# All 33 input projections first, as three products of rounded parts: a change to a two-block kernel on one Trainium2 core

## The chip, the cores and the metric

The kernel runs on one core of a Trainium2 chip. The core has TensorE (PE in the profile; its weight loads are PEld), VectorE (DVE), ScalarE (ACT), GpSimd (POOL) and SyncE (SP), which issues transfers. The metric is the device time of one execution in microseconds; lower is better. A profiled execution gives, beside its time, the span from its first to its last instruction.

## The reference

Two blocks run one after the other on `x` of 1024 positions by 1024 channels, all in float32. The change lies in the mixers of the first block:

```python
p = h @ w_in[l]                        # h: 1024 x 1024, w_in: 1024 x 4224 (33 columns of 128)
y_rwkv = rwkv7_group(p[..., :RWKV_COLS], ...)
y_sb = stick_breaking_group(p[..., RWKV_COLS:], ...)
y = jnp.concatenate([y_rwkv, y_sb], axis=-1) @ w_out[l]
x = x + gate[:, None, :] * y
# rwkv7_group, 8 heads of 64: shift, decay, then a recurrence over 1024 positions
state = state * w_t + sa[..., None] * b_t + v_t[..., None] * k_t     # sa = state . (-kk_t)
y_t = einsum('bhij,bhj->bhi', state, r_t)
# ... group norm, bonus term, times silu(g)
# stick_breaking_group, 8 heads of 64, strictly causal:
z = q k^T / 8; log_1m = where(mask, log_sigmoid(-z), 0)
attn = where(mask, exp(log_sigmoid(z) + reversed_cumsum(log_1m) - log_1m), 0); o = attn @ v
# ... rmsnorm per head, times silu(g)
```

The second block (an HGRN2 mixer and a convolutional feed-forward network) follows; the change leaves its arithmetic as it is.

## The kernel before

The program is a row of stages, each with one function per engine. The stage in question is `mixers_*`, which stands between the prologue (`prologue_*`, which makes the modulated and normalised `hT`, 1024 channels by 1024 positions) and the output product (`out_*`). All engines meet at its end (`phase_done`).

**The order.** The work of the mixers is written as streams of steps (`chain_steps`, `prep_steps`, `stick_steps`, `modulation_steps`). `scheduled` merges them into one list, `order1`, at build time: it holds a cost in microseconds per engine and step (`model1`), the "lanes" that steps share, the five PSUM banks of the ring `R` and the four slots of the weight ring `W`, and each time takes, of the steps that could start by the time TensorE is free, the one whose stream has most work left behind it. A `need` step holds a stream until another stream's `done`. Every engine then issues its part of the steps in this one order, so an engine that waits in a step holds up all steps behind it on that engine.

**The streams.** Heads come in pairs, `ht` from 0 to 3.
- `prep_steps`: the projections of the low-rank columns `IN_Z` and, per pair, of r, k, v; the token shift (two VectorE passes over a 128x1024 tile); the low-rank products, the key norm and the scaling by decays.
- `chain_steps`: per pair, two halves of four chunks of 128 positions. For a half, the inverse of a triangular matrix by doubling (`inv`, `lvl`, `lvl2`, `lvl3`, on 128x128 blocks, four at a time), then the recurrence over its chunks (`c1`, `c2`, `c3`, each waiting for the one before). After two halves, norm and gate (`ysum` to `rmix`), the gate being a projection. All of it is one stream: a half's inverse starts after the recurrence of the half before.
- `stick_steps`: per pair, the projections of q, k, v, then 12 items (a block of 128 queries by up to 512 keys). An item is scores (`s1`), a softplus on ScalarE, a reversed scan on VectorE (`sw`), transposes (`s2`) and the product with v (`s3`). Then norm, gate projection, `smix`.
- `modulation_steps`: 32 small products with the modulation weights of later stages, each with a transfer of 512 or 1024 KB of weights before it.

A projection takes a 512 KB column of `w_in` and for each of two halves of 512 positions accumulates eight float32 matmuls (`part` is the first four):

```python
for k in range(0, 4) if kind == "part" else range(4, KT):
    i = mm(t, R.ap(n), W.ap(("in", ct))[:, tile_cols(k)], hT[:, k, bank_cols(g)], k == 0, k == KT - 1)
```

ScalarE copies the bank to the tile that needs it (`raw`, `sq`, `sk`, `sv`), or makes a sigmoid of it that VectorE multiplies back (`gate`). GpSimd fills `tb` and `ttb` with identities ahead of each inverse and issues the transfers of the finished mixer outputs to DRAM. SyncE issues the weight transfers in the order of the ring.

The feed-forward network of the same kernel already makes its products from rounded parts: ScalarE copies a weight tile into a `float32r` tile (`wp`), VectorE subtracts it from the original for the rest, and each product is high x low, low x high and high x high, in one bank.

Of the kernel before, what the change touches and what calls it, by code (L numbers as in the profile page):

```python
# [16 lines left out]
P = 128  # L17
# [150 lines left out]
def scheduled(streams, model, banks, ring, urgent, weights=lambda step: (None, 0, False), slots=1, load=0.0):  # L168
# [10 lines left out]
    free = dict.fromkeys(("PE", "ACT", "DVE", "POOL"), 0.0)  # L179
# [82 lines left out]
def build(nc, x, cols, fconst, iconst, lora_w, ctx, w_ada, w_in, w_out, w_ada2, w_hg, w_hgo, w_up, w_down, out):  # L262
    with ExitStack() as stack:
# [41 lines left out]

        mix_dram = nc.dram_tensor("mix_kept", [KT, P, SEQ], F32).ap()
# [42 lines left out]
        def mod_source(b, k, half):  # L349
# [6 lines left out]
        hT = sb("hT1", [P, KT, SEQ], st=s1)  # L356
        lora = sb("lora", [P, 4 * P], st=s1)
        raw = sb("raw", [P, SEQ + 1], st=s1)
        TILES = ("zt", "v", "mneg", "tmp", "r0", "r1", "k0", "k1", "a0", "a1", "kk0", "kk1", "vt0", "vt1",
                 "bo0", "bo1", "ktok", "btok", "yt", "sq", "sk", "sv", "svt")  # L360
        T = {n: sb(f"tile_{n}", [P, SEQ], st=s1) for n in TILES}
        zbuf = [[sb(f"z{h}{i}", [P, BANK], st=s1) for i in range(2)] for h in range(2)]
        attn_t = [sb(f"attn_t{h}", [P, BANK], st=s1) for h in range(2)]
        lt, mt, rb, rk, tb, ttb, ub = ([sb(f"{n}{h}", [P, BANK], st=s1) for h in range(2)]
                                       for n in ("lt", "mt", "rb", "rk", "tb", "ttb", "ub"))
# [3 lines left out]
        in_chunk = sb("in_chunk", [P, SEQ], BF16, st=s1)  # L369
# [9 lines left out]
        rstd_set, xs_set, turned, h_dve, h_act = (sem(n) for n in ("rstd_set", "xs_set", "turned", "h_dve", "h_act"))  # L379
        ic_set = sem("ic_set")  # L380
        ada_tiles = [T[n] for n in ("zt", "v", "mneg", "tmp", "ktok", "btok", "yt", "sq", "sk", "sv", "svt")] + [raw[:, 1:SEQ + 1]]
# [35 lines left out]

        def prologue_pool(g):
# [4 lines left out]
            for b in (*lt, *mt, *rb, *rk):  # L423
                g.e.memset(b, 0.0).then_inc(cells_set, 1)
# [4 lines left out]
        def prologue_scalar(a):  # L429
# [6 lines left out]
            for g in range(NB):  # L436
# [9 lines left out]
                a.e.activation(cells_of, cells_of, ACT.Exp, scale=-0.5).then_inc(rstd_set, 1)  # L446
                a.wait_ge(rstd_set, g + 1)
# [3 lines left out]
            for u in range(1, NB * KT, 2):  # L451
                g, k = divmod(u, KT)
                a.wait_ge(turned, u + 1)
                a.e.activation(hT[:, k, bank_cols(g)], bank[1 + u % 7], ACT.Identity, scale=gain1[:, k:k + 1],
                               bias=mod1[:, k:k + 1]).then_inc(h_act, 1)

# [26 lines left out]
        def prologue_vector(v):  # L483
# [15 lines left out]
            v.wait_ge(mod1_out, 3)  # L499
            for u in range(0, NB * KT, 2):  # L500
                g, k = divmod(u, KT)
                v.wait_ge(turned, u + 1)
                v.e.tensor_scalar(hT[:, k, bank_cols(g)], bank[1 + u % 7], gain1[:, k:k + 1], mod1[:, k:k + 1],
                                  ALU.mult, ALU.add).then_inc(h_dve, 1)
            v.mark(v.e.memset(raw[:, 0:1], 0.0))
# [11 lines left out]

        def prep_steps():
            for t in range(NB):
                yield from halves("proj", IN_Z, t)  # L520
            yield ("tanh",)
            for ht in range(4):
                if ht >= 2:
                    yield ("need", ("chain", ht - 2))
                for ct in (IN_R, IN_K, IN_V):
                    for t in range(NB):
                        yield from halves("proj", ct + ht, t)
# [6 lines left out]
                yield ("kmix", ht)  # L534
                yield ("rsum", ht)
# [6 lines left out]
        def chain_steps():  # L542
            for ht in range(4):
                yield ("need", ("prep", ht))
                for g in range(NB):
                    yield ("ktok", ht, g)
                for g in range(NB):
                    yield ("btok", ht, g)
                for hf in range(2):
                    yield ("inv", ht, hf, 0)  # L550
# [10 lines left out]
                    for h in range(2):  # L561
                        yield ("lvl3", ht, hf, h)
                    for i in range(4):
                        for kind in ("c1", "c2", "c3"):
                            yield (kind, ht, hf, i)
                yield ("done", ("chain", ht))
                yield ("ysum", ht)
                yield ("ysq", ht)
                yield ("ynorm", ht)
                for t in range(NB):  # L570
                    yield from halves("gate", IN_G + ht, t)
# [2038 lines left out]
```

## Time and profile before

| | us |
|---|---|
| median of 3 runs (3422.33 to 3428.26) | 3423.33 |
| the profiled execution: time | 3428.4 |
| the profiled execution: span | 3426.6 |
| prologue, until the first projection | 47.6 |
| mixers, until the last projection's end | 1265.4 |
| all after the mixers | 2113.6 |
| TensorE busy over the span | 2941.2 (86%) |
| VectorE busy over the span | 1710.4 (50%) |

Busy times are the union of an engine's instructions. Matmuls overlap, so the mean of one is longer than the step from one to the next. A float32 matmul of the program is two MATMUL records in the trace, a `float32r` one is one record. The granted clock (PEclk) is a share of full speed, where 1.0 is 2.4 GHz and 0.5 is 1.2 GHz.

### The profile page before, as it was taken

How to read it: one execution, taken by the hardware profiler on the slowest of the kernel's cores; microseconds unless marked ns; L12 is line 12 of the kernel's file. 1: busy time of each engine (PE TensorE's matmuls, PEld its weight loads, DVE VectorE, ACT ScalarE, POOL GpSimd, SP SyncE). 2: the span in 40 equal slices, each digit the busy share in tenths (PEclk: the TensorE clock that was granted, in tenths of full speed). 3: DMA queues.
4: the chain of work that ended last, by engine and by line, in shares of the span. 5: the costliest groups of instructions: out<-in, count | busy, mean ns of one | idle time of the engine just before them, and what ended most of it. 6: DMA issues, size and time to landing. Idle time of an engine off the chain costs nothing.

```text
span 3426.6 us, 36883 instructions
## 1 busy us (share of the span) xinstructions
PE 2941.2 (86%) x15412; PEld 2123.9 (62%) x15412; DVE 1710.4 (50%) x2651; ACT 1066.8 (31%) x1704; POOL 54.3 (2%) x107
## 2 busy tenths in 40 slices
PE   6988899899889887938879789787796899999995
PEld 3345646754665663436757668666544788888884
DVE  1254724841673562243643634526313576676675
ACT  3223323331442341243433424425213212222212
POOL 0000000000000000000000000000000000000000
PEclk9989999899899997968989889899798899999997
DMA  5224210001001003010001010010111111111101
GB/s 199 84 101 141 75 37 25 1 25 37 1 1 37 7 1 153 38 48 25 20 25 37 19 37 26 13 49 20 69 54 37 43 37 56 56 37 56 56 31 49
DMA packets 43797, 159.86 MB, mean 47 GB/s; under 512 B 4848, under 2 KB 5232, under 8 KB 43632
## 3 DMA queue, kind: packets, MB, share of 16 engines
q1 hardware_dynamic: 40464, 145.97, 12.2%
q0 software_dynamic: 3168, 11.54, 0.8%
q8 instruction: 122, 2.00, 0.2%
q14 instruction: 43, 0.35, 0.0%
HBM read 141.76 MB, written 15.73 MB: 46 GB/s over the span
## 4 chain that ended last, share of the span: by engine, by line
PE 77%; DVE 11%; ACT 6%; issue 3%; DMA 2%; SPq 1%; POOLq 0%; DVEq 0%; POOL 0%; ACTq 0%
PE bank L341 75%; PE bank L903 1%; DVE z L1119 1%; DMA w<-w_ada 1%; DVE states_hi L2038 1%; DVE w_r L1938 1%; PE bank L1749 1%; DVE X L1908 1%; DVE z L1126 0%; DMA raw<-w_ada 0%; DVE ot L1931 0%; DMA ow<-w_out 0%; ACT L334 0%; DMA ht<-mix_kept 0%; ACT z L1298 0%
## 5 line engine op out<-in xcount | busy, mean ns | idle before, releaser
L341 PE MATMUL bank<-hT,w 128*128 128x512 f32 x1056 | 467.0, 598 | 5.5 <-DMA w<-w_in 3.8
L341 PE MATMUL bank<-X_r,wp 128*128 128x512 f32 x1408 | 435.2, 390 | 0.0
L341 PEld LDWEIGHTS bank<-hT,w 128*128 128x128 f32 x1056 | 198.9, 192 | 247.9 <-issue 238.9
L341 PEld LDWEIGHTS bank<-X_r,wp 128*128 128x128 f32 x1408 | 265.6, 189 | 55.5
L341 PE MATMUL bank<-h_low,wh 128*128 128x512 f32 x640 | 262.7, 410 | 23.9 <-DVE w_r L1938 23.9
L341 PE MATMUL bank<-hT_low,wp 128*128 128x512 f32 x704 | 275.6, 391 | 6.9 <-DVE hT_low L2414 6.9
L341 PE MATMUL bank<-h_high_r,w_r 128*128 128x512 f32 x640 | 255.1, 399 | 0.0
L341 PE MATMUL bank<-h_high_r,wh 128*128 128x512 f32 x640 | 254.5, 398 | 0.0
L341 PE MATMUL bank<-wd,fa 128*128 128x512 f32 x1056 | 244.8, 393 | 10.2 <-issue 9.0
L341 PEld LDWEIGHTS bank<-wd,fa 128*128 128x128 f32 x1056 | 200.1, 190 | 53.2 <-issue 9.4
L1410 DVE TENSOR_TENSOR prod<-bank,rows 128x512 f32<-128x512 f32 x208 | 142.5, 685 | 180.0 <-PE bank L341 180.0
L341 PEld LDWEIGHTS bank<-h_low,wh 128*128 128x128 f32 x640 | 124.0, 194 | 53.8 <-DVE w_r L1938 28.3
L341 PEld LDWEIGHTS bank<-hT_low,wp 128*128 128x128 f32 x704 | 132.8, 189 | 35.0 <-DVE hT_low L2414 7.3
L341 PEld LDWEIGHTS bank<-h_high_r,wh 128*128 128x128 f32 x640 | 123.6, 193 | 27.6
L341 PEld LDWEIGHTS bank<-h_high_r,w_r 128*128 128x128 f32 x640 | 124.3, 194 | 24.4 <-issue 0.7
L1412 DVE TENSOR_TENSOR h_high<-h_high,prod 128x512 f32<-128x512 f32 x192 | 132.9, 692 | 6.7
L2494 ACT ACTIVATE fraw<-bank 128x512 f32<-128x512 f32 x88 | 52.2, 594 | 226.5 <-PE bank L341 226.5
L1271 ACT ACTIVATE ub<-bank 128x512 f32<-128x512 f32 x96 | 56.7, 596 | 166.7 <-PE bank L341 166.7
L341 PE MATMUL bank<-tb,lt 128*128 128x128 f32 x768 | 104.7, 288 | 2.1 <-DVE tb L1045 1.1
L341 PE MATMUL bank<-ttb,ub 128*128 128x128 f32 x768 | 101.6, 276 | 3.6 <-ACT ub L1271 3.6
L1055 DVE COPY_PREDICATED tb<-ic,bank 128x512 f32<-128x512 int8 x80 | 58.4, 731 | 92.0 <-PE bank L341 91.9
L341 PEld LDWEIGHTS bank<-tb,lt 128*128 128x128 f32 x768 | 95.6, 199 | 12.4 <-issue 5.7
(435 smaller groups left out, 4842.0 us busy)
## 6 DMA issues: line engine op xcount, KB each, us to landing
w<-w_ada SPq DMA_DIRECT2D x60, 512.0 KB, 4.6
w<-w_up SPq DMA_DIRECT2D x44, 512.0 KB, 3.8
w<-w_hg SPq DMA_DIRECT2D x40, 512.0 KB, 3.7
w<-w_in SPq DMA_DIRECT2D x33, 512.0 KB, 4.0
w<-w_down SPq DMA_DIRECT2D x22, 512.0 KB, 3.7
mixT<-mix_kept SPq DMA_DIRECT2D x8, 512.0 KB, 7.3
X<-x SPq DMA_DIRECT2D x8, 512.0 KB, 13.0
x_kept<-X POOLq DMA_DIRECT2D x8, 512.0 KB, 2.9
```

What stands on the lines that cost most here:

```text
L341: return t.e.matmul(o, lhsT, rhs, start=start, stop=stop, skip_group_check=True)
L903: i = t.e.transpose(R.ap(n + h)[:, tile_cols(j)], zbuf[h][b % 2][:, tile_cols(j)], C["ident"])
L1055: v.e.copy_predicated(quad(tb[h]), rep(M[f"low{m}"]), quad(R.ap(n))).then_inc(R.empty(n), 1)
L1119: written[h] = v.mark(v.e.tensor_tensor_scan(back, one.broadcast_to([P, width]), back, first, ALU.mult, ALU.add))
L1271: a.e.activation(ub[h], R.ap(n), ACT.Copy).then_inc(R.empty(n), 1)
L1410: v.e.tensor_tensor(prod[g], Q.ap(n), gate_row[:, bank_cols(g)], ALU.mult).then_inc(Q.empty(n), 1)
L1412: v.e.tensor_tensor(X[:, t, bank_cols(g)], X[:, t, bank_cols(g)], prod[g], ALU.add).then_inc(x_sum, 1)
L1749: i = t.e.transpose(Q.ap(n)[:, tile_cols(j)], src[:, tile_cols(c)], C["ident"])
L1908: i = v.e.tensor_tensor_scan(b[:, at:at + CTX][:, ::way], chunk_start, lf[:, at:at + CTX][:, ::way], 0.0, ALU.mult, ALU.add)
L1938: v.e.tensor_tensor(split_low(key), W.ap(key), split_high(key).bitcast(F32), ALU.subtract).then_inc(w2_low, 1)
L2038: i = v.e.scalar_tensor_tensor(out=to, in0=at[:, c, :], scalar=dec[part][:, GROUP * g + c:GROUP * g + c + 1], in1=Q.ap(n + odd)[:, tile_co ...
L2494: a.e.activation(fraw[:, 1 + g * BANK:1 + (g + 1) * BANK], Q.ap(n), ACT.Copy).then_inc(Q.empty(n), 1)
```

## The change

All 33 projections are made first, in the order `AHEAD`, from rounded parts, and 29 of them are kept in DRAM (`ahead_dram`, 512 KB each) until a stream reads them back.

- Prologue: `hT` is no longer kept whole. Each of its 16 blocks is made in a staging tile, rounded by ScalarE into `h1_high`, and VectorE subtracts for `h1_low`. The fills of `lt`, `mt`, `rb`, `rk` leave the prologue.
- A new stream `split_steps` splits each weight column (`ws`: ScalarE copy, VectorE subtract, up to two columns ahead), and `ahead_steps` makes the 29 kept projections (`keep`); `prep_steps` makes the four of the first pair (`proj`). ScalarE copies or takes the sigmoid, VectorE multiplies for the gates, GpSimd issues the transfer to DRAM.
- `inverse_steps`, `chain_steps`, `y_steps` and `prep_steps` are now four streams; `mt`, `rb`, `rk`, `ttb`, `yt` and `raw` come in pairs, so that the inverse of a half may run while the half before is in its recurrence. All but `prep_steps` begin after the last projection (`all_ahead`).
- New `back` steps on SyncE's queue bring kept tiles back. The rounded `h1` tiles lie in the memory of the inverse's and the attention's tiles, so the `back` transfers and GpSimd's 14 fills of `lt`, `mt`, `rb`, `rk` wait for the last projection.
- Elsewhere some semaphores are merged and some waits on an engine's own result become `settle`.

```diff
+            for at in (u - 1, u):                               # prologue, ScalarE
+                a.e.activation(h1_high[:, at % KT, bank_cols(g)], h1_whole(at), ACT.Copy).then_inc(h_high, 1)
...
+            v.e.tensor_tensor(h1_low[:, k, bank_cols(g)], h1_whole(at), h1_high[:, k, bank_cols(g)].bitcast(F32),
+                              ALU.subtract).then_inc(h_low, 1)
...
+        def split_steps():
+            for i, ct in enumerate(AHEAD):
+                if i >= 2:
+                    yield ("need", ("used", AHEAD[i - 2]))
+                yield ("ws", ct)
+                yield ("done", ("ws", ct))
+        def ahead_steps():
+            for ct in KEPT:
+                yield ("need", ("ws", ct))
+                for t in range(NB):
+                    yield from halves("keep", ct, t)
+                yield ("done", ("used", ct))
...
-        def chain_steps():
+        def inverse_steps():
+            yield from all_ahead()
             for ht in range(4):
                 yield ("need", ("prep", ht))
                 for hf in range(2):
+                    at = 2 * ht + hf
+                    if at >= 2:
+                        yield ("need", ("c", at - 2))
                     yield ("inv", ht, hf, 0)
...
+        def chain_steps():
+            yield from all_ahead()
...
+                for hf in range(2):
+                    yield ("need", ("inverse", 2 * ht + hf))
                     for i in range(4):
                         for kind in ("c1", "c2", "c3"):
                             yield (kind, ht, hf, i)
+                    yield ("done", ("c", 2 * ht + hf))
...
-        order1 = scheduled([chain_steps(), prep_steps(), stick_steps(), modulation_steps()], model1, BANKS1, 5,
+        order1 = scheduled([inverse_steps(), chain_steps(), y_steps(), split_steps(), prep_steps(), ahead_steps(), stick_steps(), modulation_steps()], model1, BANKS1, 5,
...
-                        i = mm(t, R.ap(n), W.ap(("in", ct))[:, tile_cols(k)], hT[:, k, bank_cols(g)], k == 0, k == KT - 1)
+                        high, low = h1_high[:, k, bank_cols(g)], h1_low[:, k, bank_cols(g)]
+                        mm(t, R.ap(n), w[:, tile_cols(k)], low, k == 0, False)
+                        mm(t, R.ap(n), rest[:, tile_cols(k)], high, False, False)
+                        i = mm(t, R.ap(n), w[:, tile_cols(k)], high, False, k == KT - 1)
...
+                if kind == "keep" and step[2] == NB - 1:        # GpSimd
+                    i = KEPT.index(step[1])
+                    for t in range(NB):
+                        g.wait_ge(*r_out1("keep", step[1], t))
+                    g.e.dma_start(ahead_dram[i], ahead_out[i % 2]).then_inc(ahead_kept[i % 2], 16)
...
+                    if ht == 0 and hf == 0:
+                        g.wait_ge(*last_ahead)
+                        for i, kept in enumerate(ahead_kept):
+                            g.wait_ge(kept, 16 * len(KEPT[i::2]))
+                        for b in (*lt, *mt[0], *rb[0], *rk[0], *mt[1], *rb[1], *rk[1]):
+                            g.e.memset(b, 0.0).then_inc(cells_set, 1)
```

## Rows read from the trace of the kernel before

**Rows 1.** The page: TensorE's busy share in 40 equal slices, in tenths

```profile
PE   6988899899889887938879789787796899999995
```

**Rows 2.** Stretches: us, busy (records) of PE, PEld, DVE, ACT, POOL; clock; DMA; GB/s

```profile
0.00:47.60 47.60, 19.37 (x132) 11.47 (x133) 7.62 (x18) 27.28 (x41) 7.87 (x25) 0.96 0.89 346
47.60:1313.00 1265.40, 1142.89 (x6176) 721.69 (x6176) 619.97 (x1088) 414.80 (x776) 21.10 (x35) 0.93 0.12 40
1313.00:3426.60 2113.60, 1778.97 (x9105) 1390.70 (x9104) 1082.78 (x1546) 624.68 (x887) 25.33 (x47) 0.90 0.13 44
```

**Rows 3.** The mixers' stretch, instructions on hT alone (the projections)

```profile
47.60:1313.00 1265.40, 466.68 (x1056) 198.90 (x1056) 0.00 (x0) 0.00 (x0) 0.93 0.12 40
```

**Rows 4.** The chain of work that ended last, within the mixers' stretch, by line

```profile
by line: PE bank L341 73.2%; issue 4.8%; PE bank L903 3.0%; DVE z L1119 2.3%; DMA w<-w_ada 2.0%; DVE z L1126 1.3%; ACT z L1298 0.9%; DMA w<-w_in 0.9%; PE bank L755 0.9%; DVE z L1109 0.8%; ACT z L1295 0.8%; ACT z L1301 0.7%; DVE ttb L1049 0.
```

**Rows 5.** Timeline of TensorE: float32 projections, then two triples of rounded products (28 triples apart)

```profile
59.72 36.21 PE L341 MATMUL bank<-hT,w 128*128 128x512 f32 x84
...
2699.67 0.62 PE L341 MATMUL bank<-X_r,wp 128*128 128x512 f32 x2
...
2718.71 0.62 PE L341 MATMUL bank<-X_r,wp 128*128 128x512 f32 x2
```

**Rows 6.** Timeline where the prologue meets the mixers

```profile
41.70 5.84 DVE L503 TENSOR_SCALAR hT<-bank,small 128x512 f32<-128x512 f32 x8
...
47.45 0.70 DVE L508 CAST ic<-tile_vt 128x1024 int8<-128x1024 int32 x1
...
47.63 27.70 PE L341 MATMUL bank<-hT,w 128*128 128x512 f32 x64 [0.92 <-DVE hT L503]
```

**Rows 7.** Groups that split in the feed-forward stage: ScalarE and VectorE, median in ns

```profile
L2468 ACT ACTIVATE wp<-w x44: 1039/1043/1058, 2603.1 to 3342.5; 128x1024 fp32r<-128x1024 f32 x44
L2402 DVE TENSOR_TENSOR wp<-w,wp x44: 1217/1225/1226, 2604.3 to 3349.8; 128x1024 fp32r<-128x1024 f32 x44
...
L2486 ACT ACTIVATE X_r<-prod 128x512 fp32r<-128x512 f32 x16 | 10.1, 630 | 24.8 <-DVE prod L2412 24.8
...
L2414 DVE TENSOR_TENSOR hT_low<-prod,X_r x16: 691/692/693, 2611.1 to 2647.5; 128x512 fp32r<-128x512 f32 x16
```

**Rows 8.** GpSimd's groups: identity copies, transfer issues, fills

```profile
L1348 POOL COPY ttb<-fc 128x512 f32<-128x512 f32 x16 | 10.4, 652 | 146.6 <-PE bank L341 146.6
...
L424 POOL MEMSET lt<- 128x512 f32 x2 | 1.0, 524 | 0.0
```

**Rows 9.** Transfers: KB each, median us from issue to landing

```profile
w<-w_in SPq DMA_DIRECT2D x33, 512.0 KB, 4.0
...
mix_kept<-tile_yt POOLq DMA_DIRECT2D x4, 512.0 KB, 2.9
```

**Rows 10.** Four stretches of the mixers that hold next to no projection

```profile
342.00:428.00 86.00, 74.49 (x571) 58.18 (x568) 64.40 (x103) 26.10 (x49) 0.00 (x0) 0.92 0.22 77
600.00:685.00 85.00, 73.37 (x576) 62.76 (x576) 68.23 (x123) 32.64 (x69) 1.78 (x3) 0.88 0.00 1
857.00:942.00 85.00, 72.20 (x503) 57.71 (x502) 58.86 (x118) 35.04 (x74) 2.55 (x4) 0.84 0.00 1
1118.00:1210.00 92.00, 80.29 (x624) 66.78 (x623) 57.43 (x120) 34.52 (x81) 2.34 (x4) 0.91 0.02 7
```

**Rows 11.** A recurrence, the inverse after it, and a second recurrence

```profile
600.00:632.00 32.00, 26.15 (x162) 20.13 (x164) 25.00 (x48) 12.51 (x28) 1.78 (x3) 0.73 0.00 1
632.00:685.00 53.00, 47.22 (x418) 42.63 (x416) 43.23 (x76) 20.13 (x42) 0.00 (x0) 0.97 0.01 1
910.00:942.00 32.00, 24.81 (x167) 19.61 (x167) 24.06 (x51) 12.66 (x29) 1.94 (x3) 0.73 0.00 1
```

**Rows 12.** The attention's scans, two to an item: first and last of those four stretches; the last pair

```profile
342.00:428.00 86.00, 7.80 (x7) 0.92 0.22 77
...
1118.00:1210.00 92.00, 9.28 (x12) 0.91 0.02 7
1124.00:1282.00 158.00, 20.07 (x23) 0.90 0.01 4
```

More of the change, by code:

```diff
@@ L525, in prep_steps @@
                 for ct in (IN_R, IN_K, IN_V):
-                    for t in range(NB):
-                        yield from halves("proj", ct + ht, t)
+                    if ht:
+                        yield ("need", ("used", ct + ht))
+                        yield ("back", ct + ht)
+                        yield ("shift", ct + ht)
+                    else:
+                        yield from projected(ct)
                 for which in range(2):
@@ L565, in chain_steps, with y_steps @@
                             yield (kind, ht, hf, i)
+                    yield ("done", ("c", 2 * ht + hf))
                 yield ("done", ("chain", ht))
+        def y_steps():
+            yield from all_ahead()
+            for ht in range(4):
+                yield ("back", IN_G + ht)
+                yield ("need", ("chain", ht))
                 yield ("ysum", ht)
@@ L569, in chain_steps @@
                 yield ("ynorm", ht)
-                for t in range(NB):
-                    yield from halves("gate", IN_G + ht, t)
                 yield ("rmix", ht)
+                yield ("done", ("rmix", ht))
         STICK = [(qb, kc) for qb in range(TT) for kc in range(qb // 4, -1, -1)]
@@ L581, in stick_steps @@
         def stick_steps():
+            yield from all_ahead()
             for ht in range(4):
-                for ct in (SB_Q, SB_K, SB_V):
-                    for t in range(NB):
-                        yield from halves("proj", ct + ht, t)
+                if ht == 0:
+                    yield ("back", SB_Q)
+                    yield ("back", SB_K)
+                yield ("back", SB_V + ht)
                 for g in range(NB):
@@ L599, in stick_steps @@
                 yield ("onorm", ht)
-                for t in range(NB):
-                    yield from halves("gate", SB_G + ht, t)
                 yield ("smix", ht)
@@ L629, in model1 @@
                 return {
[L630 removed]
+                    "s1": lambda: (["stick", "z", item, ("from", SB_K + step[1])], [("PE", 0.1 + 0.86 * width), ("ACT", 0.9 + 2.7 * width)]),
                     "sw": lambda: (["z", item], [[("DVE", 0.5 + 1.2 * width)], [("DVE", 0.3 + 2.3 * width)],
@@ L637, in model1 @@
             heads = [("head", 0), ("head", 1)]
+            slot = ("slot", (2 * step[1] + step[2]) % 2) if kind in ("inv", "lvl3", "c1", "c2", "c3") else None
             return {
```

441 lines of the change are left out of this document (270 added, 171 removed).

## The prediction, made before the changed kernel ran

> **What bounds the kernel now.** I read the page first, then the time by stretches, the chain of waits within the mixers, the groups, and last the timeline where stages meet. The slices show TensorE busy at 80 to 90% nearly everywhere [rows 1], so I ask which stage the change touches and what ends its waits. The mixers run from 47.6 to 1313.0; the 2113.6 us after them keep their work [rows 2]. In those 1265.4 us TensorE is busy 1142.9, or 90%, and VectorE 620.0, or 49% [rows 2]. Within that stretch the chain of waits lies on TensorE for more than three quarters; the next entries are single per cents of attention steps and weight transfers [rows 4]. The reader should see a stage bound by TensorE's work with VectorE far behind, in which projections make up 466.7 us [rows 3].
>
> That average hides two kinds of time. Where there are almost no projections, four stretches of 348 us together, TensorE is busy 300.4 us (86%) and VectorE 248.9 (72%, up to 80% from 600 to 685) [rows 10]. There both engines are near their limit. These stretches matter, because after the change everything behind the projections looks like them. Within one of them the recurrence of a half (600 to 632) has TensorE busy 26.2 of 32 us at a granted clock of 0.73, the inverse after it 47.2 of 53 at 0.97 [rows 11].
>
> **The prologue's end.** Before, both engines make the 16 blocks of h from 41.70 on and the first projection starts at 47.63 [rows 6]. After, VectorE makes eight of them (5.84 us [rows 6]) and subtracts 16 times at 0.692 [rows 7], 11.1 us. ScalarE's share is no longer: as many blocks and 16 roundings at 0.630 [rows 7], 10.1. So VectorE is done at 41.7 + 16.9 = 58.6, half a microsecond more for the first hand-over; behind it in its order stand three integer casts (two of 0.70 [rows 6], the third, an eighth of that size, estimated at 0.2), then the rest of the first weight column at 1.225 [rows 7]. First product at about **62: +14.4 us**. From below it could be +9 (the first products need half of h alone, if its order let it go), from above +20 (each hand-over between the two engines exposed). The eight fills that leave GpSimd cost nothing now: they ran in the prologue, while transfers were awaited.
>
> **The projections.** Before, 84 records take 36.21 us, 0.431 each, two to a matmul: 0.862 [rows 5]. A triple of rounded products of the same shape takes 0.680: 28 of them lie between 2699.67 and 2718.71 [rows 5]. 33 columns x 2 halves x 8 = 528, so 359.0 us instead of 466.7 (455 at the pace of the timeline, the rest in stretches at a lower clock): **-107.7 us of TensorE's work**. The Trainium skill, "FP8 and Floating Point Precision", section "TensorE Precision Notes", says that a true float32 product takes four passes and a reduced one reads truncated values; three single passes for four would make 0.647 a triple and 341 us. The rows give 0.680, and the sum goes by them.
>
> What must hide behind these products: per column of 10.9 us, ScalarE rounds the weights (1.043) and VectorE subtracts (1.225) [rows 7], and two columns may be split ahead; ScalarE's two copies, at 0.63 each like its roundings, leave its share at 2.3 of 10.9. The incoming column lands in 4.0 us and the kept tile's transfer in 2.9 [rows 9]; each has two buffers or more. So the splitting costs nothing. If that cover failed, with each split in front of its own products, it would be 33 x 2.3 = 76 us.
>
> Beside the projections TensorE makes the first pair's low-rank products, sums and transposes, about 9 us, estimated from counts at 0.43 for a 128x512 float32 record [rows 5] (20 records), and 4 us of hand-overs between banks: phase end at 62 + 359 + 9 + 4 = **434**.
>
> **The turn.** Nothing of the inverse or the attention starts before the last projection. GpSimd waits for the last kept tile (2.9 [rows 9]), fills eight buffers before the first triangular tile may be written and six more behind them (14 x 0.524 = 7.3), then copies four identities at 0.652 [rows 8]: 12.8 us until the second step of the inverse can run on VectorE. Behind that wait, in VectorE's order, stand the first attention items and the modulation sums. Meanwhile SyncE brings back q and k (4.0 each [rows 9]) and TensorE has modulation products until its banks fill. Bounds 4 and 14; I take **10**, nearer to GpSimd's chain since nothing covers a VectorE that waits. The rest begins at 444.
>
> **The rest.** Three readings of the same rows.
> - By subtraction: 1265.4 - 466.7 = 798.7 us of the stage were not projections [rows 2, 3]; 9 + 4 of them now lie in the first phase: 786. In a recurrence 26.2 us of TensorE's time at clock 0.73 would be 19.7 at 0.97 [rows 11]; 12.3 of 32 us are thus open, 98 for eight halves, if each ran under another half's inverse, which the split streams allow. VectorE is 78% busy in that stretch too, so I take half: 737.
> - By VectorE: 620.0 less 25 for the first pair, 11 for 16 gate products (0.69 each, as its other 512-wide passes [rows 7]) and 4 for the shift of the low-rank tile and early modulation sums leaves 580. At the 80% of the densest stretch (68.2 of 85 [rows 10]) that is 725.
> - By records: 6176 - 1056 = 5120 on TensorE were not projections [rows 2, 3]; less 36 in the first phase, 5084. At the densest stretch's 576 in 85 us [rows 10]: 750.
> I take **735**. Lower end: TensorE without a gap, its busy time apart from projections, 676.2 - 13 = 663. Upper end: the pace of 857 to 942, 503 in 85 us: 859.
>
> The other edits: the waits that become `settle` order the same instructions, and the semaphores that merge count the same events. The `back` transfers stand on SyncE before later weights; a late one delays the modulation weights behind it, and those products fill gaps only. The gates no longer need a product when a mixer ends; that gain lies in the subtraction.
>
> **Sum.** The stage ends at 444 + 735 = 1179 instead of 1313: -134 us. From the profiled execution's 3428.4 that is 3294. That execution lies 5 us (0.15%) over the median of the runs; about 0.2% is what a measurement of this kernel tells from no change, so I leave it.
>
> **The rivals.**
> - *No denser than before* (18 in 100). If the overlap of inverse and recurrence gains nothing, since VectorE is already at 72% where projections are absent, the rest runs at the mean of the four stretches, 2274 records [rows 10], less 22 of projections that fall there, in 348 us: 6.47 per us, 786 us, so 3345. For it: both engines are dense there. Against it: the recurrences' low clock [rows 11].
> - *Denser* (10): no gaps on TensorE, 663 us, so 3222. Against it: VectorE would need 580/663 = 87%.
> - *The attention's chain sets the end* (5). Its 48 items follow each other and now begin at 444. The four stretches hold 39 scans (7 in the first, 12 in the last [rows 12]), 17.8 us an item: 857 us, end at 1301, and the norm behind it: about 3417, no change. From 18.1 an item on it is a loss. Against it: the last pair took 23 scans in 158 us, 13.7 an item [rows 12], once the other streams left it room.
> - *Slower: the rest runs as the recurrences did* (5). The projections are dense work that keeps TensorE's clock up (0.97 beside 0.73 [rows 11]). With them all in front, the rest is short products that wait for VectorE and ScalarE. Were all of it at the recurrences' pace, 162 records in 32 us or 5.1 per us, it would be about 1000 us, end at 1444, so 3559. It decides from below 5084/869 = 5.85 records per us. For it: that pace occurs twice [rows 11]. Against it: the slowest whole stretch made 5.92. The Trainium skill, "TensorE: Matmul & The Clock Gate", section "Loop structure matters more than you think", warns of just this: matmuls that wait between short bursts let the clock drop to half. The trace agrees in kind, with 0.73 where records are sparse.
> - *The splits are not hidden* (2): +76, so 3370. The feed-forward stage, with the same splits, keeps its pace [rows 5].
>
> **How the numbers follow.** The forecast, with the rest between 680 and 770, has 60 in 100 and by itself means 3239 to 3329. The range takes in the second rival, the unhidden splits and half of the third: 3225 to 3390, about 82 in 100. Faster by over 0.2%: 60 + 18 + 10 + 2 and 1 of the attention's 5, 91; slower: 5 and 2 of those, 7; within 0.2%: 2.
>
> **What would show it.** In the trace after: first projection near 62; 1584 rounded products in about 370 us with TensorE over 95% busy at a clock near 1.0; no more than 15 us without attention or inverse behind them; then TensorE near 88% and VectorE near 79% busy to the end of the stage at about 1179, at a clock over 0.9. The forecast is wrong if the rest keeps stretches at 0.73, if VectorE passes 85% (then it is the bound) or stays under 70% (then waits in the common order are), or if the 2113.6 us behind the stage change.

## The result and the profile after

The changed kernel takes 3464.82 us (median; 3463.22 to 3466.25), the kernel before on the same chips 3425.8 (3422.33 to 3428.26): a ratio of 1.0115, 95% interval 1.0097 to 1.0132. It is 1.2% **slower**; the forecast was 3294, faster with 91 in 100. The profiled execution after took 3466.25 us, 172 more than forecast.

The page of the changed kernel, its slices of TensorE's busy time and granted clock (answering to [rows 1]):

```profile
PE   6989898998988745947878879788786899999995
...
PEclk8999999998989855978989989899798899999998
```

There is a dip in slices 14 to 16 (about 1126 to 1386 us) that the kernel before does not have: the end of the mixers. The changed kernel by stretches: projections, turn, recurrences with attention, attention alone, the stages behind (answering to [rows 2]; columns as there):

```profile
61.00:553.00 492.00, 435.45 (x1820) 320.94 (x1820) 117.82 (x131) 102.43 (x133) 15.09 (x29) 0.94 0.34 114
553.00:571.00 18.00, 9.30 (x68) 6.05 (x68) 2.75 (x4) 3.81 (x10) 9.72 (x19) 0.72 0.86 314
571.00:1186.00 615.00, 550.45 (x4419) 459.30 (x4420) 448.52 (x816) 250.31 (x498) 21.52 (x33) 0.92 0.07 24
1186.00:1351.00 165.00, 83.74 (x390) 47.93 (x388) 88.27 (x170) 78.46 (x158) 1.06 (x2) 0.60 0.09 32
1351.00:3464.00 2113.00, 1780.14 (x9104) 1391.32 (x9104) 1082.20 (x1546) 622.80 (x885) 25.27 (x47) 0.90 0.12 44
```

Against the forecast, by which the stage ends at 1179. In the changed kernel I count its end at 1351, about 21 us before the next stage's first product, as 1313 lies before that product in the kernel before:

| term | forecast | after | miss |
|---|---|---|---|
| first product | 62 | 60.9 | -1 |
| projections and what runs beside them | 372 | 492 | +120 |
| turn | 10 | 18 | +8 |
| the rest | 735 | 780 | +45 |
| stages behind | 2113.6 | 2113 | 0 |

The whole miss lies in three terms, most of it in two. These lean on each other: what the first phase did not finish or took in besides changes what is left for the rest, as e9 below shows.

**The first phase** is not TensorE at its peak: it is busy 435 of 492 us at a clock of 0.94. The changed kernel's list of waits for 61 to 553 (waiting tile, releaser; us in total, times, longest):

```profile
DVE w_r L1097 <- ACT w L1350: 67.1, 17, 24.5
...
PEld bank L342 <- DVE w_r L1097: 43.1, 18, 3.7
PE bank L342 <- DVE w_r L1097: 29.8, 16, 2.9
...
PE bank L342 <- issue: 21.5, 6, 6.9
...
ACT w L1350 <- DMA w<-w_in: 8.7, 9, 2.0
```

TensorE waits for the weights' low part (`w_r`) 16 times, VectorE for the rounding on ScalarE, and ScalarE hardly ever for the transfer. Six more holes, 21.5 us together, end with a modulation product, which the list puts down to no engine ("issue"); the longest two end about 7 us after the issue of `w_ada` transfers, so a wait for those weights is likely there, but not shown. What ScalarE did meanwhile stands in the timeline of the changed kernel around one of the holes (start, us, engine, line, operation; in square brackets the engine's idle time before the row and what ended it):

```profile
256.68 0.39 PE L342 MATMUL bank<-h_high,w 128*128 128x512 f32 x1
257.00 1.06 PE L342 MATMUL bank<-w,cz 128*32 128x512 f32 x8
257.11 0.60 ACT L1362 ACTIVATE ahead<-bank 128x512 f32<-128x512 f32 x1 [4.89 <-PE bank L342]
257.60 1.05 ACT L1414 ACTIVATE tile_v<-tile_tmp 128x1024 f32<-128x1024 f32 x1
258.54 1.05 ACT L1350 ACTIVATE w<-w 128x1024 fp32r<-128x1024 f32 x1
259.62 1.22 DVE L1097 TENSOR_TENSOR w_r<-w,w 128x1024 fp32r<-128x1024 f32 x1 [0.80 <-ACT w L1350]
260.29 1.06 ACT L1350 ACTIVATE w<-w 128x1024 fp32r<-128x1024 f32 x1 [0.70 <-DMA w<-w_in]
260.90 0.50 PE L342 MATMUL bank<-h_low,w 128*128 128x512 f32 x1 [2.84 <-DVE w_r L1097]
```

ScalarE sat idle for 4.89 us before the copy at 257.11, with the next column's rounding (1.05 us) behind that copy in its order. The copy needs the last product of the column, so the rounding starts when TensorE has already run dry; one modulation product (1.06) is all that stands in the hole of 3.8 us. The column itself was no reason to wait: its transfer was issued at 241.66, and the median from issue to landing is 3.6 us in this phase. This is the shape of the rival "The splits are not hidden". The Trainium skill, "PSUM — Partial Sum Buffer", section "Engine vs sequencer instructions", calls the queues of ScalarE and VectorE strict FIFO; the trace agrees, with a rounding that could have run in those 4.89 us.

**The rest.** The attention's scans in the changed kernel (columns: us, VectorE's busy time in them with their count, clock, DMA, GB/s; answering to [rows 12]):

```profile
571.00:1186.00 615.00, 59.88 (x66) 0.92 0.07 24
1186.00:1336.00 150.00, 28.34 (x31) 0.60 0.10 35
```

When the last recurrence ends at 1186, 33 of the 48 items are done; the other 15 run alone, at 10.1 us each, with TensorE half idle and its clock at 0.60. Beside the other streams an item took 18.7 us. The changed kernel's timeline of VectorE shows why; one item's passes are L1262, L1272 (scan) and L1279:

```profile
703.78 1.28 DVE L1262 SCALAR_TENSOR_TENSOR z<-bank,z 128x512 f32<-128x512 f32 x2
704.97 2.45 DVE L1272 TENSOR_TENSOR_SCAN z<-small,z 128x512 f32<-128x512 f32 x2
707.34 0.70 DVE L1209 COPY_PREDICATED tb<-ic,bank 128x512 f32<-128x512 int8 x1
708.10 0.74 DVE L1212 COPY_PREDICATED ttb<-ic,bank 128x512 f32<-128x512 int8 x1
...
710.97 1.34 DVE L1199 COPY_PREDICATED rk<-ic,bank 128x512 f32<-128x512 int8 x2 [0.35 <-PE bank L342]
712.21 1.27 DVE L1279 TENSOR_TENSOR z<-bank,z 128x512 f32<-128x512 f32 x2
```

The subtraction could start at 707.3 and starts at 712.2: six passes of the inverse stand before it in the one common order, some of them waiting for TensorE. Over the 33 items beside the other streams the mean wait is 2.61 us from the end of the softplus on ScalarE to the first pass, 2.27 from there to the scan and 2.77 from the scan to the subtraction; alone it is 0.28, 0.19 and 0.04. That is 7.1 of the 8.6 us by which an item is slower beside the other streams. This is the rival "The attention's chain sets the end".

### The profile page after: what moved, and what is told of

It is laid out like the page before. It is cut to its first block, busy times and chain, and to the rows that moved or that the text cites. A ratio compares the mean times of both kernels' runs of the same rounds, so it can differ in the third digit from the quotient of the medians.

```text
span 3464.5 us, 38204 instructions
## 1 busy us (share of the span) xinstructions
PE 2885.7 (83%) x15940; PEld 2238.0 (65%) x15940; DVE 1759.5 (51%) x2701; ACT 1095.9 (32%) x1743; POOL 74.6 (2%) x142
## 4 chain that ended last, share of the span: by engine, by line
PE 61%; DVE 10%; ACT 6%; issue 5%; DMA 1%; SPq 0%; POOL 0%; POOLq 0%; DVEq 0%; ACTq 0%
PE bank L342 60%; DVE z L1272 1%; PE bank L1918 1%; DVE w_r L2107 1%; DVE states_hi L2207 1%; PE bank L1048 1%; DVE X L2077 1%; DMA ow<-w_out 0%; DVE ot L2100 0%; DVE z L1279 0%; ACT z L1452 0%; DVE prod L2580 0%; ACT L335 0%; ACT wh L2274 0%; DMA ht<-mix_kept 0%
## 5 line engine op out<-in xcount | busy, mean ns | idle before, releaser
L342 PE MATMUL bank<-h_low,wh 128*128 128x512 f32 x640 | 262.6, 410 | 23.9 <-DVE w_r L2107 23.9
L342 PE MATMUL bank<-h_low,w 128*128 128x512 f32 x528 | 217.5, 412 | 29.9 <-DVE w_r L1097 29.8
L342 PE MATMUL bank<-h_high,w_r 128*128 128x512 f32 x528 | 214.8, 407 | 0.0
L342 PE MATMUL bank<-h_high,w 128*128 128x512 f32 x528 | 213.6, 405 | 0.0
L342 PEld LDWEIGHTS bank<-h_low,w 128*128 128x128 f32 x528 | 103.6, 196 | 74.2 <-DVE w_r L1097 43.1
L342 PEld LDWEIGHTS bank<-h_high,w 128*128 128x128 f32 x528 | 103.7, 196 | 24.2
L342 PEld LDWEIGHTS bank<-h_high,w_r 128*128 128x128 f32 x528 | 103.6, 196 | 23.3
```

The lines of the kernel that those rows point to most:

```text
L342: return t.e.matmul(o, lhsT, rhs, start=start, stop=stop, skip_group_check=True)
```

## Theories

*Theory 1*: the holes of the first phase come from where the order puts the split (step `ws`). Rival: the weights' ring, or the modulation products let in between, take the time. *Theory 2*: the rest is set by the attention's chain, slowed because other streams' passes stand between its own on VectorE. Rival: the recurrences' work, or VectorE's and TensorE's total work, sets the pace.

## The experiments

All times are medians of device time. "Behind starts" is the first product of the next stage; in the kernel before that is 20.7 us after the mixers' end as the forecast counts it. "Item" is the mean time from one attention item's first VectorE pass to the next one's, over the items begun while recurrences run (before, b1 and b2: over the whole stage).

| kernel | us | last projection | item | recurrences end, items done | behind starts | from there to the end |
|---|---|---|---|---|---|---|
| before | 3425.8 | 1313 | 23.2 | 1256, 46 | 1333.7 | 2093 |
| after | 3464.8 | 552 | 18.7 | 1186, 33 | 1372.4 | 2092 |
| e1 splits first, all stages | 3406.6 | 436 | 23.4 | 1152, 30 | 1365.3 | 2040 |
| e9 splits first, mixers only | 3456.9 | 436 | 23.4 | 1151, 30 | 1365.3 | 2089 |
| e4 modulation late | 3511.8 | 518 | 23.9 | 1181, 27 | 1420.4 | 2093 |
| e5 float32 products | 3540.5 | 638 | 18.4 | 1261, 33 | 1445.9 | 2093 |
| e2 short inverse | 3381.8 | 556 | 20.9 | 944, 17 | 1284.9 | 2095 |
| e7 passes together | 3409.6 | 556 | 14.9 | 1268, 47 | 1320.6 | 2090 |
| e8 both edits | 3319.2 | 435 | 16.5 | 1249, 48 | 1280.0 | 2037 |
| e10 both, modulation later | 3343.9 | 447 | 16.9 | 1264, 48 | 1303.7 | 2038 |
| e11 both, short inverse | 3257.3 | 435 | 17.6 | 1076, 36 | 1218.0 | 2037 |
| e12 both, 32 items | 3248.8 | 442 | 18.7 | 1178, 32 | 1209.2 | 2038 |
| b1 before, splits first | 3373.2 | 1315 | 23.2 | 1258, 46 | 1335.0 | 2039 |
| b2 before, both edits | 3370.4 | 1310 | 22.7 | 1284, 48 | 1329.6 | 2041 |

**e1: the splits first.** In the function that merges the streams, a split is taken as soon as it can begin:

```diff
-heads.append((begin(step), urgent(...), k))
+heads.append((begin(step), -math.inf if step[0] == "ws" else urgent(...), k))
```

> One change to the changed kernel: the merging of the streams always takes a split of a weight column first when it can start, instead of by the work left behind it. Theory 1 (the order puts each split behind the products of the column before, so TensorE waits for it and modulation products are put into the holes): the first phase, 492 us in the changed kernel, loses its 56 us of gaps, the restarts at a low clock and some 20 modulation products: about 395 us, last projection near 455 instead of 552. Theory 2 (behind it the attention's chain sets the end, slowed by whatever runs beside it): the rest, 780 us, grows by the modulation products and the second pair's preparation that now fall into it, by 20 to 50, so the kernel takes 3390 to 3420. Rival to 2 (the attention's pace of 16.2 us an item is its own): the whole 97 us are gained, about 3368. Rival to 1 (the splits wait for weight transfers or for the two staging tiles): the first phase stays over 470.

3406.64 us, a ratio of 0.9938 (0.9921 to 0.9954) to the kernel before. The last projection ends 116 us earlier, and the first phase is what had been forecast. But the mixers end only 7 us earlier: an item now takes 23.4 us beside the recurrences, and 18 of 48 are left when these end. In this trace the three waits of an item are 4.1, 3.6 and 3.3 us beside the recurrences, longer than in the changed kernel. The other 52 us come from the stages behind, which I had not expected: the order of the stage behind the mixers has `ws` steps too. So the time lies in the expected 3390 to 3420 by luck; the rest grew by about 100 us, not by 20 to 50.

**e9: the same in the mixers alone**, whose splits are the ones with two fields:

```diff
-heads.append((begin(step), urgent(...), k))
+heads.append((begin(step), -math.inf if step[0] == "ws" and len(step) == 2 else urgent(...), k))
```

> The splits go first in the mixers' order alone, not in the later stage. If the gain of 51 us behind the mixers in the earlier experiment came from the later stage's own splits, it is gone here: 2113 us behind the mixers as in the changed kernel, and the time about 3455, 7 to 10 us under it. If it came from how the mixers end, it stays, and the time is about 3405.

3456.85 us, 1.0089 (1.0074 to 1.0104). The stages behind take 2089 us again, so the 52 us were their own. By stretches in e9: projections, turn, recurrences with attention, attention alone:

```profile
60.00:436.00 376.00, 374.71 (x1610) 298.99 (x1610) 62.89 (x64) 74.08 (x102) 15.06 (x28) 1.00 0.26 90
436.00:461.00 25.00, 13.54 (x51) 4.34 (x50) 5.36 (x12) 8.33 (x14) 9.35 (x19) 0.66 0.79 280
461.00:1151.00 690.00, 587.72 (x4574) 466.82 (x4574) 489.63 (x846) 253.04 (x491) 25.39 (x33) 0.90 0.15 52
1151.00:1343.70 192.70, 99.27 (x464) 56.92 (x462) 102.50 (x199) 91.28 (x186) 1.07 (x2) 0.58 0.08 28
```

TensorE is busy 374.7 of 376 us at a clock of 1.00. Theory 1 stands: with one edit of the order the splitting is hidden. The edit also moves most modulation products behind the phase (5 of 44 transfers of `w_ada` are left in it); e4 shows that this alone does not close the holes. And e9 shows that in this order the first phase decides almost nothing: 116 us gained there left 8 in the time. With the first phase as forecast, the rest takes 690 + 193 = 883 us, where 735 were forecast.

**e4: modulation products only after the last projection:**

```diff
 def modulation_steps():
+    yield from all_ahead()
     for b in range(1, len(MODS)):
```

> One change to the changed kernel: the modulation products may not start before the last projection. Theory 1 (the gaps of the first phase come from the place of the splits in the order): without anything to put into them the gaps stay, 2 to 3 us for every split or pair of splits that the products wait for, so that the first phase is still about 450 to 465 us (492 less the 30 of modulation products). Rival (the gaps come from the modulation products, which take two of four slots of the weight ring and their transfers): without them TensorE runs on, 375 for the products and 17 for the pairs' preparation, about 395. In both the modulation products go to the rest; the kernel takes 3460 to 3500 by theory 1, 3400 by the rival.

3511.79 us, 1.0243 (1.0223 to 1.0264). The first phase gets some 35 us shorter, 30 of them TensorE's busy time, and the holes stay: 405 of 457 us busy, and 49.8 of the 52 us of idle time are now 17 waits for `w_r` (below, the stretch and its line in the list of waits). They don't come from the modulation products, which had been filling some of them and had six of their own. The phase is as theory 1 expects (450 to 465); the time lies 12 us over the 3500 that I gave for it, and behind the phase an item takes 23.9 us.

```profile
61.00:518.00 457.00, 405.20 (x1615) 317.71 (x1613) 80.63 (x81) 90.38 (x122) 15.01 (x28) 0.94 0.19 69
...
PE bank L342 <- DVE w_r L1098: 49.8, 17, 5.3
```

**e5: one float32 product of the rounded parts for each three** (leaves out the low parts' products; the splits remain).

```diff
-mm(t, R.ap(n), w[:, tile_cols(k)], low, k == 0, False)
-mm(t, R.ap(n), rest[:, tile_cols(k)], high, False, False)
-i = mm(t, R.ap(n), w[:, tile_cols(k)], high, False, k == KT - 1)
+i = mm(t, R.ap(n), w[:, tile_cols(k)].bitcast(F32), high.bitcast(F32), k == 0, k == KT - 1)
```

> The changed kernel with one float32 product for each three rounded ones, of the rounded parts alone (the low parts are left out); rounding, splitting, keeping and order as they are. It tells what the products' form is worth in this order. If TensorE's products set the pace of the first phase: 528 x (0.862 - 0.70) = 85 us more, less what of the gaps a longer column hides; 3520 to 3550. If the splits or the transfers to memory set it: no change, 3465.

3540.45 us in one execution. The projections end 86 us later, the kernel 76 us later. So the form of the product did bring its gain; without it the new order, splits and all, would be some 115 us over the kernel before.

**e2: a short inverse** (five of its six doubling levels are left out; the lines that follow from it are not shown):

```diff
-LEVELS = (2, 4, 8, 16, 32)
+LEVELS = ()
```

> The changed kernel without five of the six doubling levels of the triangular inverse (LEVELS is empty; only the step from 64 to 128 is left), so its inverse is not one. That takes some 216 us of TensorE's and 130 us of VectorE's work out of the streams beside the attention, and nothing out of the attention. Theory 2 (the attention's chain sets the end and is slowed by what runs beside it): items that took 19 us beside the recurrence streams come down to 12 or 13, the rest from 780 to 570 to 640, the kernel takes 3250 to 3320. Rival (the chain's pace is its own): no change, 3465. Rival (the rest is bound by the sum of the work): the same fall as theory 2 at most, 3250; which of the two is told by the run with fewer attention items.

3381.77 us in one execution, over the 3250 to 3320 that I had expected by theory 2. The recurrences end 242 us earlier, with only 17 items done at 20.9 us each; I had expected 12 to 13. Less work of the streams in all does not make an item faster beside them: its waits are 4.6 us before the first pass, over 3 before the scan and 1.8 before the subtraction. That speaks against the rival of theory 2 and for a cause in the order itself.

**e7: an item's passes together.** While an item's scan or subtraction is next in its stream, nothing else is taken:

```diff
-t, _, k = min((h for h in heads if h[0] <= soonest), key=lambda h: h[1])
+held_up = [h for h in heads if lists[h[2]][at[h[2]]][0] == "sw" and lists[h[2]][at[h[2]]][-1]]
+t, _, k = min(held_up or (h for h in heads if h[0] <= soonest), key=lambda h: h[1])
```

> The order keeps an attention item's three VectorE passes together (no other stream's pass between them); nothing else changes. Theory A (the attention's chain sets the end of the rest, and its passes wait in VectorE's order behind passes of other streams, 2.3 to 2.8 us at each of three places): the waits from first pass to scan and from scan to subtraction fall from 2.27 and 2.77 to under 0.6 us, the item's period beside the other streams from 18.7 to about 15, the last scan from 1336 to about 1270, and the kernel to about 3400. Theory B (VectorE's or TensorE's total work sets the pace of the rest): the period stays near 18.7, the recurrences end no earlier, and the kernel stays at 3455 to 3475.

3409.61 us, 0.9954 (0.9939 to 0.9969): 55 us under the changed kernel, from the common order alone, with the same work on every engine. In e7's timeline of VectorE the three follow each other, and the inverse comes behind:

```profile
688.85 1.20 DVE L1273 TENSOR_TENSOR_SCAN z<-small,z 128x512 f32<-128x512 f32 x1
...
690.15 1.28 DVE L1280 TENSOR_TENSOR z<-bank,z 128x512 f32<-128x512 f32 x2
691.35 0.49 DVE L1283 COPY_PREDICATED z<-ic,small 128x128 f32<-128x128 int8 x2
691.75 0.73 DVE L1210 COPY_PREDICATED tb<-ic,bank 128x512 f32<-128x512 int8 x1
```

The two waits fall from 2.27 and 2.77 us to 0.23 and 0.04; the one before the first pass stays (3.28). The item falls from 18.7 to 14.9 us. The recurrences, which now give way, end 82 us later (1268 for 1186), and both chains end together. Theory 2 stands; its rival, by which the time would not move, falls.

**e8: both edits.**

> Splits of weights first in every stage's order, and an item's three passes together. If the two places are separate losses (the first phase's holes, and the attention's chain behind it), they add up: projections end near 436 instead of 552, last scan near 1245, the later stage some 50 us shorter as with the splits alone, kernel about 3325. If the attention's chain eats the early start again, as it did when the splits alone went first (last scan only 7 us earlier), it stays at 3390 to 3410.

3319.24 us (3317.64 to 3320.53), 0.9689 (0.9675 to 0.9704): the best version here that computes all, 3.1% under the kernel before. It is 146 us under the changed kernel, more than e1's 58 and e7's 55 together: with the passes kept together the shorter first phase brings the next stage forward by 41 us (1320.6 to 1280.0), and by 7 without. In e8: projections, turn, the rest; then the rest's first 85 us:

```profile
59.00:436.00 377.00, 374.76 (x1610) 298.62 (x1610) 62.93 (x64) 74.68 (x103) 15.06 (x28) 1.00 0.25 90
436.00:455.00 19.00, 10.45 (x38) 3.48 (x38) 2.13 (x5) 5.62 (x11) 9.35 (x19) 0.55 0.78 280
455.00:1250.00 795.00, 652.21 (x5045) 512.16 (x5042) 581.77 (x1046) 353.24 (x684) 22.84 (x34) 0.89 0.15 53
...
455.00:540.00 85.00, 52.03 (x278) 16.39 (x274) 48.44 (x98) 22.70 (x51) 0.00 (x0) 0.76 0.78 274
```

**b1 and b2: the kernel before with these edits** (splits first; both, as in the diffs above). Its mixers have no `ws` step.

> The kernel before with the splits of the later stage first in its order; its mixers split no weights and keep their order. If the gain belongs to the later stage, the mixers end at 1313 as before and the rest takes about 2062: 3375. If it needs the changed mixers, the time stays within 5 us of 3426.

> The kernel before with both edits of the order: splits of weights first (only its later stage has such steps) and an item's three passes together. Its mixers are bound by TensorE's work (90% busy) and its attention ends just behind its recurrences, so with theory A (the chain matters where it sets the end) the mixers end within 15 us of 1313 and the time is that of splits first alone, 3360 to 3390. If the passes kept together are worth as much here as in the changed kernel (56 us), it is about 3320, and nothing of the best time so far would be the change's own.

b1: 3373.18 us, 0.9845 (0.9828 to 0.9861); all of it lies behind the mixers. b2: 3370.36, 0.9830 (0.9814 to 0.9847): keeping the passes together is worth 3 us there, which the two intervals don't tell from nothing. The likely reason is that TensorE is busy nine tenths of that stage and the attention ends with the recurrences anyway. In b2 the mixers' stretch is as it was:

```profile
47.60:1315.00 1267.40, 1128.07 (x6180) 714.06 (x6178) 619.06 (x1092) 436.13 (x795) 22.77 (x36) 0.93 0.12 41
```

So of e8's gain 52 us belong to the later stage, and the change itself, under the same two edits, is worth about 50 us (3370.4 - 3319.2 = 51; 48 by the two ratios), or 1.5%, where 134 were forecast.

**e10: modulation products only after the first pair's recurrence**, with both edits:

```diff
 def modulation_steps():
+    yield ("need", ("chain", 0))
     for b in range(1, len(MODS)):
```

> Both edits of the order in the changed kernel, and the modulation products only after the first pair's recurrence. In the kernel with both edits their 45 weight transfers fill 436 to 555 (DMA 78% busy there, TensorE 61% at a clock of 0.76). If those transfers delay the first pair's work, that stretch becomes denser and the time falls by 10 to 25 us, to about 3300; if the stretch is thin because little else is ready yet (one pair's attention and one inverse), the products only leave a hole and cost it again later: 3320 to 3340.

3343.9 us, 0.9752 (0.9738 to 0.9767), 25 over e8 and a little over the 3320 to 3340 that I gave for the second case. In e10 the same 85 us have hardly a transfer and are as thin:

```profile
455.00:540.00 85.00, 54.92 (x318) 35.46 (x319) 63.99 (x119) 45.28 (x94) 8.80 (x18) 0.69 0.08 30
```

So the second case holds: the transfers are not what keeps that stretch thin. TensorE is 61 to 65% busy there with them and without, as it would be if little else is ready yet, and the products moved away cost their time again later.

**e11 and e12: what sets the rest once both edits are in.** e11 leaves out five doubling levels as e2 does, e12 sixteen of the 48 items (the lines that follow from it are not shown):

```diff
-STICK = [(qb, kc) for qb in range(TT) for kc in range(qb // 4, -1, -1)]
+STICK = [(qb, kc) for qb in range(TT) for kc in (0,)]
```

> Both edits of the order, and five of the six doubling levels of the inverse left out (some 1890 of 5080 TensorE records and 111 of 590 us of VectorE's work behind the projections). The rest takes 795 us with the levels. If the engines' shared work sets it, it shrinks with that work, to 510 (TensorE's records) up to 650 (VectorE at 73%): 3035 to 3175. If the attention's chain of 48 items sets it, it takes 48 x 13 to 15 us, 620 to 720: 3145 to 3245. If the recurrences' own steps set it, it ends with them, below 500 us, and then at the attention's 10 us an item alone.

> Both edits of the order, and 32 of the 48 attention items (the four blocks of a pair that lie off the first 512 keys are left out). If the attention's chain sets the rest, it falls until the recurrences' chain ends last, which took 615 us in the changed kernel with 33 items beside it: 3120 to 3180. If the recurrences' chain or the engines' shared work sets it, the rest keeps 700 us or more: 3220 to 3300.

One execution each: 3257.25 and 3248.84 us. The rest in e11, then in e12:

```profile
455.00:1190.00 735.00, 497.37 (x3124) 330.19 (x3122) 476.56 (x890) 307.20 (x601) 22.49 (x35) 0.73 0.17 58
...
455.00:1185.00 730.00, 613.55 (x4756) 489.48 (x4756) 504.48 (x830) 302.77 (x548) 30.47 (x46) 0.90 0.17 59
```

e11 loses 38% of TensorE's records and gains only 62 us: 36 items are done when the recurrences end, and the chain makes 15.5 us an item over all 48, a little over the 13 to 15 that I had given it. So TensorE's work in all does not set the rest. e12 loses a third of the items and gains 70 us: there the recurrences end last (1178), and the time lies in the range that I gave for the recurrences' chain or the engines' shared work. e12 does not part these two: TensorE is still 84% busy and VectorE 69%. Its attention also starts later than in e8 (first scan at 579 for 456). With less of the other beside it, either chain still needs some 730 us, and both whole, sharing engines in one order, about 800. Neither was run alone; at the 10.1 us of an item alone, 48 items would be some 485 us, an estimate.

## Why the prediction was wrong

**Right.** The first product (60.9 for 62). The projections' form: with the splits in time they take 376 us as forecast (372), TensorE over 99% busy at a clock of 1.00; in e8 its work in the mixers is 102 us less than in [rows 2] (374.8 + 10.5 + 652.2 + 3.5 = 1041 for 1142.9), where 107.7 were forecast. The stages behind keep their 2113 us.

**"So the splitting costs nothing" failed (+120 us).** It compared capacities, 2.3 us of ScalarE and VectorE to 10.9 of TensorE, and did not ask what stands before a split in ScalarE's order. I had priced this at 76 us with 2 in 100, and waved it off with the feed-forward stage [rows 5]. That stage does keep its pace (728 us from its first such product to its last, 730 in e2); but the stage between it and the mixers, whose steps are merged by the same function, had such holes too, in the trace from before, and gains 52 us in b1. TensorE's waits for that stage's `w_r`, in the kernel before (1333.7 to 2500) and then in b1 (1335 to 2500):

```profile
PE bank L341 <- DVE w_r L1938: 52.1, 17, 14.2
...
PE bank L341 <- DVE w_r L1938: 27.2, 8, 14.2
```

The phase's 116 us over e9 are 35 of modulation products that moved in (e4) and some 81 of holes and what follows them: TensorE was idle 57 us, and after a hole its clock is down. The changed kernel around the hole shown above:

```profile
245.70:257.00 11.30, 11.30 (x44) 8.81 (x43) 3.31 (x5) 1.86 (x3) 0.00 (x0) 0.87 0.24 88
257.00:260.90 3.90, 1.06 (x9) 0.15 (x8) 1.91 (x2) 3.10 (x4) 0.53 (x1) 1.00 0.67 182
260.90:275.00 14.10, 14.10 (x54) 11.40 (x55) 4.63 (x4) 1.64 (x3) 0.00 (x1) 0.88 0.29 102
```

The granted clock is 0.88 over the 14.1 us behind it, between its two levels of 0.5 and 1.0 (1.2 and 2.4 GHz), and 54 records fit in; in e9 and e8, without such holes, it is 1.00 throughout. The Trainium skill, "TensorE: Matmul & The Clock Gate", section "Loop structure matters more than you think", shows matmuls kept back to back that stay warm, and a long wait for a transfer before every matmul that lets the engine go cold. The trace agrees in kind, with waits of 2 to 4 us for a split; I had set that section against the rest, and it bore on the first phase as well.

**The turn (18 for 10)** went through GpSimd, as forecast, but longer: it waits 7.81 us for the last kept tile instead of 2.9, which alone makes the 12.8 us of GpSimd's chain 17.7; and I had taken 10, less than that chain. The changed kernel's timeline:

```profile
552.92 0.53 POOL L1496 DMA_DIRECT2D ahead_kept<-ahead  x1 [13.76 <-ACT ahead L1362]
...
561.26 0.98 POOL L1504 MEMSET lt<- 128x512 f32 x2 [7.81 <-issue]
...
569.46 1.07 POOL L1513 COPY ttb<-fc 128x512 f32<-128x512 f32 x1
...
570.64 0.73 DVE L1203 COPY_PREDICATED ttb<-ic,lt 128x512 f32<-128x512 int8 x1 [0.54 <-POOL ttb L1513]
```

That it costs its whole length was not tried.

**"The rest: I take 735" failed (+45 us, and in e8 about +70).** All three readings, by subtraction, by VectorE and by records, were of throughput. None was what binds: e7 does the same work and is 55 us faster, by its order alone. What binds in the changed kernel is the attention's chain of dependent steps, held up in that order. The +45 understates this step: the first phase had taken in modulation products that were forecast to fall in the rest, and with the first phase as forecast (e9) the rest misses by 148 us. It is the step that decides the time. The rival that named the attention's chain had the mechanism and nearly the price (17.8 us an item for 18.7 beside the other streams, then 10.1 alone) and 5 in 100. What it missed is that its 17.8 was itself a product of the order: 14.9 with the passes together. Where both edits are in, the rest ends close to the rival "No denser than before" (786 us), though for another reason than the one given. The signs that I had named showed it: a stretch at a clock of 0.60 and VectorE at 53% from 1186 on, or 69% over the whole rest, where I had named 70. The rival "Slower" named the clock, but read 0.97 in [rows 11] as that of projections; it is an inverse's, and the projections show 1.00 in e9. The range, too, names its rivals off by one: "No denser" (3345) and the unhidden splits lie in it, "Denser" (3222) just below.

**Open.** Why the rest still takes about 800 us in e8 is not settled. One part can be read: the wait before an item's first pass, which the edit leaves, is 4.9 us in e8 and 3.3 in e7, and this is the whole of the 1.6 us by which an item is slower there (16.5 for 14.9), some 75 us over 48 items. What makes that wait longer was not tried. Nor was it followed why splits first gain 52 us in the later stage, beyond the 25 us of shorter waits for its `w_r`.

## What to carry to other kernels

A step is hidden only if nothing that stands before it on its in-order engine waits for the work meant to hide it; free capacity does not show that. When a merged order runs short steps of several streams on one engine, count what stands between two steps of the longest chain, and keep a chain's consecutive passes together. After a large piece of dense work is moved ahead, price what is left by its longest dependency chain, not by its engines' busy shares.

## What was not expected of the hardware

The kept tiles' transfers landed in 6.9 us after issue, not in the 2.9 of [rows 9], while the modulation weights' transfers ran beside them; in e8, with 5 such transfers for 44 in that phase, it was 3.5, and as much in e4, with none. The list of transfers of the changed kernel and of e8 in the first phase:

```profile
w<-w_ada SPq DMA_DIRECT2D x44, 512.0 KB, 5.4
...
ahead_kept<-ahead POOLq DMA_DIRECT2D x29, 512.0 KB, 6.9
```

```profile
ahead_kept<-ahead POOLq DMA_DIRECT2D x28, 512.0 KB, 3.5
w<-w_ada SPq DMA_DIRECT2D x5, 512.0 KB, 3.4
```

A triple of rounded products took a little more than the 0.680 us of [rows 5]: in e8 100 us between 200 and 300, all at full clock, hold 435 records, 145 triples at 0.69. By the four passes that the Trainium skill, "FP8 and Floating Point Precision", section "TensorE Precision Notes", gives a true float32 product, three such passes would take three quarters of 0.862 us, or 0.647, an estimate; the measured 0.69 is higher.
